# The last norms of an encoder layer begin on partial token sums, and the rows of the last two experts are normed again

**Trace summary.** One profiled execution on the slowest core, in us unless ns is written; L12 is line 12 of the kernel. 1 busy time (PEld: TensorE's weight loads), 2 busy tenths in 40 slices (PEclk: granted clock), 3 DMA queues, 4 the chain that ended last, 5 costly groups with the idle time before them and its releaser, 6 DMA issues.

```text
span 1340.9 us, 19105 instructions
## 1 busy us (share of the span) xinstructions
PE 1258.2 (94%) x7182; PEld 1033.8 (77%) x7183; DVE 701.3 (52%) x890; ACT 622.6 (46%) x844; POOL 345.2 (26%) x306
## 2 busy tenths in 40 slices
PE   5999899999999999989999999679999999989992
PEld 4888867788878888956788878667788888878871
DVE  4233367422476333267512474868755765785456
ACT  4222376533233222277632240767754665775445
POOL 0532000000120232000000030147643746575333
PEclk9999999999999999999999999589999999999997
DMA  6742200033463322200012544479977978898553
GB/s 219 254 148 95 95 1 2 1 95 107 145 220 126 126 95 94 95 32 1 1 63 79 173 141 178 137 248 296 348 263 212 308 234 294 265 352 281 178 184 151
DMA packets 63521, 212.33 MB, mean 158 GB/s; under 512 B 12390, under 2 KB 12902, under 8 KB 62647
## 3 DMA queue, kind: packets, MB, share of 16 engines
q1 hardware_dynamic: 49052, 178.24, 38.5%
q0 software_dynamic: 11808, 24.59, 7.1%
q10 hardware_dynamic: 2592, 8.53, 1.6%
HBM read 199.00 MB, written 34.25 MB: 174 GB/s over the span
## 4 chain that ended last, share of the span: by engine, by line
PE 83%; DVE 5%; ACT 3%; POOL 3%; issue 3%; DMA 2%; SPq 0%; POOLq 0%; ACTq 0%; DVEq 0%
PE banks L737 22%; PE banks L739 22%; PE banks L738 22%; PE banks L903 2%; PE banks L867 2%; PE banks L938 2%; PE banks L1021 2%; PE banks L945 2%; PE banks L878 1%; PE banks L771 1%; POOL gated L607 1%; DMA moe_raw<-in_expert_w 1%; POOL moe_lo L665 1%; PE banks L1044 1%; ACT qkvA L1247 1%
## 5 line engine op out<-in xcount | busy, mean ns | idle before, releaser
L1465 DVE TENSOR_TENSOR wlo<-raw,whi 128x2048 fp32r<-128x2048 f32 (+1 forms) x52 | 116.0, 2231 | 183.9 <-ACT whi L1137 183.9
L1446 DVE TENSOR_TENSOR moe_lo<-moe_raw,moe_hi 128x2048 fp32r<-128x2048 f32 x81 | 183.4, 2287 | 32.5 <-ACT moe_hi L1294 30.3
L1294 ACT ACTIVATE moe_hi<-moe_raw 128x2048 fp32r<-128x2048 f32 x96 | 182.8, 1916 | 32.2 <-PE banks L739 19.6
L737 PE MATMUL banks<-xT,whi 128*128 128x512 f32 x448 | 175.7, 392 | 0.0
L738 PE MATMUL banks<-xT,whi 128*128 128x512 f32 x448 | 175.3, 391 | 0.0
L739 PE MATMUL banks<-xT,wlo 128*128 128x512 f32 x448 | 175.1, 391 | 0.0
L607 POOL TENSOR_TENSOR gated<-gated,kqv 128x512 f32<-128x512 f32 x16 | 25.3, 1597 | 496.6 <-DVE kqv L1607 496.6
L737 PE MATMUL banks<-moe_lo,xeh 128*128 128x512 f32 x368 | 146.5, 398 | 4.1 <-DVE moe_lo L1446 2.5
L737 PE MATMUL banks<-wlo,xT 128*128 128x256 f32 (+1 forms) x448 | 135.2, 302 | 13.3 <-DVE wlo L1465 13.3
L738 PE MATMUL banks<-moe_hi,xeh 128*128 128x512 f32 x368 | 144.8, 393 | 0.0
L739 PE MATMUL banks<-moe_hi,xel 128*128 128x512 f32 x368 | 144.8, 393 | 0.0
(11 more groups left out here) (273 smaller groups left out, 2321.2 us busy)
## 6 DMA issues: line engine op xcount, KB each, us to landing
moe_raw<-in_expert_w SPq DMA_DIRECT2D x192, 512.0 KB
raw<-in_front_w SPq DMA_DIRECT2D x104, 512.0 KB, 4.9
toeplitz_rows<-bias_rows POOLq DMA_DIRECT2D x4, 1152.0 KB, 13.7
kqv<-in_x_turned SPq DMA_DIRECT2D x8, 512.0 KB, 7.8
pt<-in_x SPq DMA_DIRECT2D x2, 2048.0 KB, 10.3
x_rows<-pt ACTq DMA_DIRECT2D x8, 512.0 KB, 2.7
token_sums<-pt ACTq DMA_DIRECT2D x8, 512.0 KB, 3.8
moe_raw<-token_sums SPq DMA_DIRECT2D x8, 512.0 KB, 8.7
```

The source lines that it names most:

```text
L737: mm(dst, left[0], right[1], start=first, stop=False)
L1294: A(moe_hi[m % SPLIT_E], moe_raw[m % RAW_E], ACT.Copy).then_inc(e_hi, 1)
L1446: V.tensor_tensor(moe_lo[m % SPLIT_E], moe_raw[m % RAW_E], moe_hi[m % SPLIT_E].bitcast(F32), ALU.subtract).then_inc(lo_sem(m % ECH), 1)
L1465: V.tensor_tensor(view(lo, shape), view(raw[c % 2], shape), view(hi, shape).bitcast(F32), ALU.subtract).then_inc(w_split, 1)
```

**Old kernel.**

| | us |
|---|---|
| median of 3 runs (1343.69 to 1345.16) | 1344.36 |
| the profiled execution's own time | 1342.55 |
| its span in the trace | 1340.9 |
| TensorE busy | 1258.2 (94%) |
| VectorE busy | 701.3 (52%) |
| ScalarE busy | 622.6 (46%) |
| GpSimd busy | 345.2 (26%) |

**Computes.**

```python
def hierarchical_moe(x, ...):
    ...
    for e in range(N_EXPERTS):
        a, u = jnp.split(t @ w_ei[e], 2, axis=-1)
        y = y + gate[:, e:e + 1] * ((jax.nn.silu(a) * u) @ w_eo[e])
    ...
    return layer_norm(ALPHA * x + moe, ln2_g, ln2_b)
```

**Patch.** The tiles are loaded and normed without the last two experts instead of the last one: the loads wait for the addition of the third expert from the end, in three steps as their buffers come free (`y_sb[1]` and three weight buffers), and the parameters of the norm are loaded between them. The addition of the last expert but one waits for all eight loads. The rows of the last two experts (four groups of 128) are gathered and normed again; the last expert's rows are stored once the other's stores have landed. GpSimd makes roots 0 and 1 ahead of its last addition, root 2 behind it, root 3 between the gathers and the others behind them. ScalarE and VectorE do more of their measuring and norming between the steps of the last expert, and the last chunk of weights is split behind the first of them.

```diff
-MEASURED_BY_ACT = [1, 2, 3, 4, 5, LAST, 6, 7, LAST + 1]
+MEASURED_BY_ACT = [1, 2, 3, 4, 5, 6, 7, LAST, LAST + 1, LAST + 2, LAST + 3]
...
-        sum_tile = [moe_raw[j // 2][...] for j in range(NT)]
+        sum_tile = [(y_sb[1], moe_raw[0], moe_raw[1], moe_raw[2])[j // 2][...] for j in range(NT)]
-        last_rows = [x_rows[0][:, c * D:(c + 1) * D] for c in range(2)]
+        last_rows = [x_rows[1 - b][:, c * D:(c + 1) * D] for b in range(2) for c in range(2)]
...
 # SyncE
-            for a in range(2):
-                c = (ECH - 1, POOL_C)[a]
-                sp.wait_ge(lo_sem(c), lo_by(last, c))
-                sp.dma_start(ln2p[...], (ln2_g, ln2_b)[a][0].partition_broadcast(P)).then_inc(ln2_in, 16)
-            sp.wait_ge(y_out[0], passes * (NE // 2) * 32)
+            sp.wait_ge(y_out[1], last_pair * 32 + 32)
             for j in range(NT):
+                if j == 2:
+                    sp.wait_ge(lo_sem(POOL_C), lo_by(last, POOL_C))
+                elif j in (4, 6):
+                    sp.wait_ge(lo_sem(j // 2 + 1), lo_by(last, j // 2 + 1))
                 sp.dma_start(sum_tile[j], acc_d[j * P:(j + 1) * P, :]).then_inc(sum_in[j], 16)
+                if j == 1:
+                    sp.wait_ge(e_used, last * ECH - ECH + SPLIT_E + XCH)
+                    for a in range(2):
+                        sp.dma_start(ln2p[...], (ln2_g, ln2_b)[a][0].partition_broadcast(P)).then_inc(ln2_in, 16)
...
 # GpSimd, in expert_dmas of the last expert but one (sums is True)
+                if sums:
+                    pool.wait_ge(eps_ready, 1)
+                    for j in ROOTS[0:2]:
+                        rstd(j)
                 pool.wait_ge(y_act, z * 2 + 3)
                 pool.wait_ge(y_dve, z * 2 + 3)
                 pool.wait_ge(scatter_ids_in[b], pair * 16 + 16)
+                if sums:
+                    for j in range(NT):
+                        pool.wait_ge(sum_in[j], 16)
...
+            rstd(ROOTS[2])
             pool.wait_ge(y_out[0], pair * 32 + 32)
...
-            for c in range(2):
+            for c, signal in ((0, prev_in), (1, prev_in), (2, last_in), (3, last_in)):
+                if c == 2:
+                    rstd(ROOTS[3])
                 nc.gpsimd.indirect_dma_start(out=last_rows[c], ...).then_inc(signal, 16)
-            pool.wait_ge(eps_ready, 1)
-            for j in ROOTS:
+            for j in ROOTS[4:]:
                 rstd(j)
-            for c in range(2):
-                pool.wait_ge(last_normed, c + 1)
+            for c, ready, n, signal in ((0, prev_normed, 1, prev_out), (1, prev_normed, 2, prev_out),
+                                        (2, last_normed, 1, last_out), (3, last_normed, 2, last_out)):
+                pool.wait_ge(ready, n)
+                if c == 2:
+                    pool.wait_ge(prev_out, 32)
                 nc.gpsimd.indirect_dma_start(out=out..., in_=last_rows[c], ...).then_inc(signal, 16)
...
 # ScalarE, the last expert
+            measure(1)
+            e_split(last_pair, XCH + 1 + SPLIT_E)
+            measure(2)
             gated_half(z, 0)
+            measure(3)
             acts_hi(z, 0)
-            measure(1)
+            measure(4)
             gated_half(z, 1)
-            measure(2)
+            measure(5)
             acts_hi(z, 1)
...
 # VectorE, the last expert
-            gated_half(z, 0)
-            acts_lo(z, 0)
             dve.wait_ge(sum_in[0], 16)
             statistics(0)
             dve.wait_ge(ln2_in, 32)
             normalize(0, f_last)
+            e_split(last_pair, XCH + 1 + SPLIT_E)
...
+            gated_half(z, 0)
+            normalize(1, f_last)
+            normalize(2, f_last)
+            acts_lo(z, 0)
+            normalize(3, f_last)
+            normalize(4, f_last)
             gated_half(z, 1)
-            normalize(1, f_last)
+            normalize(5, f_last)
             acts_lo(z, 1)
-            normalize(2, f_last)
-            normalize(3, f_last)
+            normalize(6, f_last)
+            normalize(7, f_last)
             dve.wait_ge(last_in, 32)
             add_last(0)
-            normalize(4, f_last)
-            normalize(5, f_last)
+            normalize(NT, prev_normed)
             add_last(1)
-            normalize(6, f_last)
-            normalize(7, f_last)
+            normalize(NT + 1, prev_normed)
             for c in range(2):
-                normalize(NT + c, last_normed)
+                normalize(NT + 2 + c, last_normed)
```

More of the change, by code:

```diff
@@ L376, in encoder_kernel @@
         pos_i, gate = rt[:, R_POS:R_POS + 3 * 2 * NT].bitcast(I32), rt[:, R_POS + 3 * 2 * NT:R_POS + 4 * 2 * NT]
-        sum_tile = [moe_raw[j // 2][:, (j % 2) * D:(j % 2 + 1) * D] for j in range(NT)]
+        sum_tile = [(y_sb[1], moe_raw[0], moe_raw[1], moe_raw[2])[j // 2][:, (j % 2) * D:(j % 2 + 1) * D] for j in range(NT)]
         at[0] = xe_at
@@ L382, in encoder_kernel @@
         fin_stats = place("fin_stats", 2 * 12)
-        fin_mv, fin_scale, fin_neg = [place(n, 2 * (NT + 2)) for n in ("fin_mv", "fin_scale", "fin_neg")]
-        out_ids, out_part_ids = place("out_ids", 2, I32), place("out_part_ids", 6, I32)
+        fin_mv, fin_scale, fin_neg = [place(n, 2 * (NT + 4)) for n in ("fin_mv", "fin_scale", "fin_neg")]
+        out_ids, out_part_ids = place("out_ids", 4, I32), place("out_part_ids", 12, I32)
         assert at[0] <= xe_at + 2 * W_BYTES
-        last_rows = [x_rows[0][:, c * D:(c + 1) * D] for c in range(2)]
+        last_rows = [x_rows[1 - b][:, c * D:(c + 1) * D] for b in range(2) for c in range(2)]
         ident_in, sel_in, rope_in, const_in = sem("ident_in"), sem("sel_in"), sem("rope_in"), sem("const_in")
@@ L432, in encoder_kernel @@
             sem(n) for n in ("f_step", "f_sum", "f_mean", "f_square", "f_var", "f_scaled", "f_root", "f_last", "f_out")]
-        ln2_in, y_last, last_in, last_added, last_normed, last_out, ids_turned, last_ready = [
-            sem(n) for n in ("ln2_in", "y_last", "last_in", "last_added", "last_normed", "last_out", "ids_turned", "last_ready")]
+        ln2_in, y_last, last_in, prev_in, last_added, last_normed, prev_normed, last_out, prev_out, ids_turned, last_ready = [
+            sem(n) for n in ("ln2_in", "y_last", "last_in", "prev_in", "last_added", "last_normed", "prev_normed", "last_out",
+                             "prev_out", "ids_turned", "last_ready")]
         by_name = {"q_copied": q_copied, "va_ready": va_ready, "b_act": b_act, "b_dve": b_dve,
@@ L544, in _ @@
             last = last_pair * 2 + 1
-            for a in range(2):
-                c = (ECH - 1, POOL_C)[a]
-                sp.wait_ge(lo_sem(c), lo_by(last, c))
-                sp.dma_start(ln2p[:, a * D:(a + 1) * D], (ln2_g, ln2_b)[a][0].partition_broadcast(P)).then_inc(ln2_in, 16)
-            sp.wait_ge(y_out[0], passes * (NE // 2) * 32)
+            sp.wait_ge(y_out[1], last_pair * 32 + 32)
             for j in range(NT):
+                if j == 2:
+                    sp.wait_ge(lo_sem(POOL_C), lo_by(last, POOL_C))
+                elif j in (4, 6):
+                    sp.wait_ge(lo_sem(j // 2 + 1), lo_by(last, j // 2 + 1))
                 sp.dma_start(sum_tile[j], acc_d[j * P:(j + 1) * P, :]).then_inc(sum_in[j], 16)
+                if j == 1:
+                    sp.wait_ge(e_used, last * ECH - ECH + SPLIT_E + XCH)
+                    for a in range(2):
+                        sp.dma_start(ln2p[:, a * D:(a + 1) * D], (ln2_g, ln2_b)[a][0].partition_broadcast(P)).then_inc(ln2_in, 16)
             for j in range(NT):
@@ L650, in bear, with rstd, expert_dmas @@
                 return nc.gpsimd.tensor_tensor(wait_bearer[:, 1 + n:2 + n], wait_bearer[:, 0:1], wait_bearer[:, 0:1], ALU.add)
-            def expert_dmas(pair, b, more):
+            def rstd(j):
+                scale = fin_scale[:, j:j + 1]
+                if j in MEASURED_BY_DVE:
+                    pool.wait_ge(f_var, MEASURED_BY_DVE.index(j) + 1)
+                    nc.gpsimd.tensor_scalar(scale, fin_mv[:, 2 * j + 1:2 * j + 2], LN_EPS / ALPHA ** 2, None, ALU.add).then_inc(f_scaled, 1)
+                else:
+                    pool.wait_ge(f_square, MEASURED_BY_ACT.index(j) + 1)
+                    nc.gpsimd.tensor_scalar(scale, scale, 1.0 / D, LN_EPS / ALPHA ** 2, ALU.mult, ALU.add).then_inc(f_scaled, 1)
+                pool.wait_ge(f_scaled, ROOTS.index(j) + 1)
+                nc.gpsimd.tensor_tensor(scale, scale, small[:, 63:64], ALU.pow).then_inc(f_root, 1)
+            def expert_dmas(pair, b, more, sums=False):
                 z = pair * 2 + b
@@ L689, in _ @@
             pair = last_pair
-            expert_dmas(pair, 0, False)
+            expert_dmas(pair, 0, False, True)
+            rstd(ROOTS[2])
             pool.wait_ge(bearer_ready, pair * 4 + 3)
@@ L697, in _ @@
             pool.wait_ge(scatter_ids_in[1], pair * 16 + 16)
+            pool.wait_ge(rows_T, pair * 8 + 16)
             bear(1).then_inc(last_ready, 1)
             pool.wait_ge(last_ready, 1)
-            for c in range(2):
```

(61 more changed lines are left out.)

**After the run.** Run time stayed within half a per cent, up by 0.44%.

The changed kernel is slower: 1348.95 us median of 20 runs (1343.95 to 1354.13) against 1342.59 of 20 runs of the kernel before (1339.42 to 1345.87), ratio 1.0044, 95% interval 1.0034 to 1.0054. That is about 5.9 us by the ratio. The profiled execution took 1349.09 us.

A forecast was written before the change was run, and what follows sets the result against it. VectorE was taken to set the end, in the last pair of experts and the norms after it. TensorE's 6 to 7 us longer wait against 4 us saved made about 2 us slower: 1346.4 us, range 1341 to 1351.

The forecast's parts named there:

- The tail behind VectorE's last split, the second `acts_lo`, gets shorter by 4.3 us: Last pair of experts, VectorE: normalize(1) to (5) move ahead of the last split, leaving about 20.4 us behind it, 4.3 less.
- 2 us had been set down: VectorE behind its last split: an estimated 2 us of waiting for the root of tile 6.
- TensorE waits 6 to 7 us longer for its second half: Second gated_half on VectorE stands behind normalize(3) and (4), whose late GpSimd roots delay TensorE's second half 6 to 7 us.
- the sum had 5.06: GpSimd's last addition now waits for two roots, starts near 1285.5 us and lands near 1297 to 1298.5.
- The power of a root, set at up to 1.42 us: GpSimd, root 3 between the gathers: up to 1.42 us for the power alone, delaying normalize(3) and (4).
- These two together make about 2 us: Last pair of experts: TensorE's 6 to 7 us longer wait against 4 us saved in the tail, about 2 us slower.
- A lower clock might cost up to 4 us more: TensorE idles about 6 us before its second half; a lower clock on the last 36 matmuls costs up to 4 us.
- The other side, 1340 us, if the addition lands early enough: Rival: addition without parameter loads beside it lands early, gated_half hardly waits, tail's 4.3 us kept, 1340 us; chance of faster 0.22.

**Why the prediction was right, and too small.**

The main cause of the loss is GpSimd's order. It runs its work one after another, and the change put two things that others wait for behind things that are not ready: roots 3 and 4 (the roots that the norms of tiles 3 and 4 need) behind an addition and gathers, and the first two row stores behind the last root. Each costs about 3.3 us at the end. With VectorE's part of the second half of the last expert put ahead of the norms of tiles 4 and 5, and so out of the wait for root 4, the kernel took 1345.07 us (ratio 1.0017 to the kernel before instead of 1.0044), with the row stores ahead of the last root 1344.79 us (1.0017), with both 1340.49 us (0.9988). With VectorE's order kept and roots 3 and 4 moved ahead of one pair of gathers each it took 1345.66 us (1.0024).

The forecast was 1346.4 us, about 2 us slower; measured were 1348.95 us and a loss of about 5.9 us. That the time came so near is in part luck: the forecast started from 1344.36 us, the median of three runs of the kernel before, and twenty gave 1342.59. The steps, each with what the trace shows, counted from the output of the last expert but one:

- *The tail behind VectorE's last split, the second `acts_lo`, gets shorter by 4.3 us.* Right in kind, a little too large: from the end of that split to the end of the last norm it was 24.71 us before and 21.33 after, 3.38 less. Behind the split VectorE waited 2.17 us for root 6, 0.72 for root 7 and 0.44 for the last root, 3.33 us, where 2 us had been set down.
- *TensorE waits 6 to 7 us longer for its second half.* Right in that the late roots hold the second half, too large in size: VectorE's `gated_half`, for which TensorE waits, began 4.76 us later (27.95 against 23.19). The last addition began 5.75 us after the output, where the sum had 5.06, because the second of its two roots ended only then (1287.19 us) and the last tiles of sums had landed at 1286.8; but it landed 9.8 us after its start (1296.97), where the kernel before took 12.4 with the loads of the norm's parameters beside it. That the loads explain this was not tried. The power of a root, set at up to 1.42 us, takes up to 1.60 in the same trace; root 3 then took 0.57, so nothing came of it. And it was not TensorE that carried the delay to the end, since VectorE never waited for the products of the second half: VectorE's own order did, and root 6, whose measuring on ScalarE stood behind the late half.
- *These two together make about 2 us.* At the last norm they did, nearly: it ended 53.07 us after the output against 51.70, 1.37 us later. With the second half out of the wait for root 4 it ended at 49.79, so the wait cost 3.28 us there and the change without it saves 1.91.
- *What was missed: the stores.* The sum ended at the last norm. Before, the last store ended 1.81 us behind it; after the change 5.43 us. The rows of the last expert but one were normed by 1325.09 and 1328.92 us, but GpSimd first waited for the variance of the last group, made its root until 1331.85, and stored them from 1332.03 on; the last expert's stores, which may go to the same tokens, then waited until 1336.85 for them to land. This term, 3.62 us, is the step that failed: the prediction priced the norms and the waits for roots and put at nothing that the redone rows now leave GpSimd in two pairs of stores, the second of which waits for the first to land. With the first pair ahead of the last root the last store ended 1.77 us behind the last norm, against 1.81 in the kernel before. The second pair waits so that the two writes of a row land in order: the Trainium skill, "DMA: Bandwidth & Descriptors", section "Two DMAs through the same engine are not ordered", says that what orders two DMAs for a kernel author is the completion semaphore. The trace shows the wait (2.30 us idle ahead of the third store); no run here shows what happens without it.
- *A lower clock might cost up to 4 us more.* The clock did fall: TensorE had no work from about 1304.9 to 1310.1 us, and then ran at 0.50 of full speed until about 1316. But VectorE did not wait for its products: the first addition of the last rows began at 1321.17, directly behind the norm of tile 7 and without idle time of VectorE ahead of it. With only the row stores moved, the mean clock of the 6 us behind the same gap was 0.76, and this addition began as late (39.77 us after the output against 39.76). What the lower clock did lengthen on the way to the end are the four transposes ahead of ScalarE's part, 1.11 us at 0.50 against 0.66 at 1.00: an estimated 0.4 us.
- *The other side, 1340 us, if the addition lands early enough.* The addition did land quicker, but root 3 stood behind two gathers as well and root 4 behind all four, so `gated_half` still waited. With both repairs above the kernel took 1340.49 us, but that does not bear the figure out: 1340 was 4.3 us below 1344.36, and against the 1342.33 us of the kernel before beside it the gain was about 1.6 us.

The two terms, 1.37 and 3.62 us, make 4.99, and 0.54 us more lies behind the last store (7.49 us to the end of the span against 6.95). The ratio says about 5.9, with an interval from 4.6 to 7.2, so no other cost is shown to be left.

**What to carry to other kernels.**

When norms, sums or copies are moved forward into idle time, list for each of them which engine makes its last input and what stands ahead of that input in that engine's order; a norm that waits in VectorE's order holds everything behind it, also the step that TensorE needs. An engine that both computes small values and issues transfers should issue a transfer that is ready before it waits for a value that is not. And carry the sum through to the landing of the last store, not to the last arithmetic: where a row is written twice and the second store has to wait for the first to land, as here, the first has to go out as soon as its rows are ready.

**What the runs showed of the hardware that was not expected.**

In the changed kernel TensorE came back at half its clock after about 5 us without work and stayed there for about 6 us of nearly unbroken matmuls. The windows table of the changed kernel, with the columns PE, PEld, VectorE, ScalarE and GpSimd busy, granted clock, DMA share and GB/s:

```profile
1304.90:1310.00 5.10, 0.01 (x1) 0.00 (x0) 3.20 (x5) 1.75 (x5) 4.63 (x5) 0.94 0.69 221
1310.00:1316.20 6.20, 6.10 (x17) 4.91 (x18) 3.99 (x5) 4.73 (x10) 0.74 (x2) 0.50 0.42 170
1316.20:1323.30 7.10, 7.03 (x31) 5.43 (x29) 6.31 (x7) 6.70 (x13) 3.48 (x5) 1.00 0.36 143
```

At 0.50, the lower of its two levels (1.2 GHz against 2.4), a matmul of 128x512 began every 0.43 us, and every 0.23 us once the clock was back. The four transposes at the head of this stretch, and the same four with the second half taken out of the wait, at a clock of 1.00 (timelines, TensorE):

```profile
1310.10 1.11 PE L1061 MATMUL banks<-ident,h_full 128*128 128x128 f32 x4 [5.18 <-DVE h_full L1867]
...
1305.51 0.66 PE L1061 MATMUL banks<-ident,h_full 128*128 128x128 f32 x4 [0.72 <-DVE h_full L1867]
```

The stretch was not the same in every run: with only the row stores moved, a gap of 5.19 us was followed by about 3 us of matmuls 0.43 us apart, and with roots 3 and 4 moved, so was a gap of 2.51 us. In the changed kernel most of it was hidden behind VectorE. The same GpSimd operation, the root of one number per partition, took 0.55 to 1.62 us in one stretch of the trace; its spans there are rough, so no price of a root should be read more finely than that.
